# Weight gates of two MLP blocks moved to VectorE, and three small reorderings around the stages of a transformer layer

**Trace summary.** The page is one execution under the profiler, slowest core; times in us unless marked ns, Lnnn a source line. Parts: engine busy times, 40 slices in busy tenths (PEclk is TensorE's granted clock), DMA queues, the critical chain, the costliest instruction groups (busy, mean ns, idle before and its releaser), DMA issues.

```text
span 1673.5 us, 27837 instructions; the slowest of 8 cores (1667.3 to 1673.5 us)
## 1 busy us (share of the span) xinstructions
PE 1559.6 (93%) x9084; PEld 784.9 (47%) x9084; DVE 843.5 (50%) x1229; ACT 576.9 (34%) x1000; POOL 412.4 (25%) x236
## 2 busy tenths in 40 slices
PE   0189999998999999989999999999999999999997
PEld 0045444445677775435444444444444444444443
DVE  0067787775878684465233333333333333333346
ACT  1045264335889894016211111111111111111145
POOL 1000045432001000130404431444134413441220
PEclk9989999999999999999999999999999999999999
DMA  9999978766667957755533546454645364536623
GB/s 172 188 250 262 169 123 140 120 82 98 113 114 118 186 102 162 149 72 85 75 64 52 78 73 101 60 77 66 101 66 79 58 101 72 79 52 101 102 75 152
DMA packets 90402, 183.74 MB, mean 110 GB/s; under 512 B 3858, under 2 KB 62994, under 8 KB 86802
## 3 DMA queue, kind: packets, MB, share of 16 engines
q0 software_dynamic: 78640, 142.65, 56.2%
q1 hardware_dynamic: 11620, 39.31, 6.8%
HBM read 316.20 MB, written 8.39 MB: 194 GB/s over the span
## 4 chain that ended last, share of the span: by engine, by line
PE 78%; DMA 9%; DVE 6%; issue 3%; ACT 2%; POOL 0%; POOLq 0%; DVEq 0%; ACTq 0%; SPq 0%
PE psum L284 76%; DMA arena<-w_ada 6%; DVE arena L291 3%; PE psum L288 1%; DVE arena L645 1%; DMA arena<-x_own 1%; DMA arena<-w 1%; ACT arena L429 1%; DMA arena<-x_oth 1%; DVE arena L432 1%; POOL arena L291 0%; POOLq L141 0%; ACT arena L647 0%; ACT arena L649 0%; DVE arena L297 0%
## 5 line engine op out<-in xcount | busy, mean ns | idle before, releaser
L284 PE MATMUL psum<-arena 128*128 128x512 bf16 (+3 forms) x8404 | 1527.8, 346 | 96.0 <-DMA arena<-w_ada 74.2
L284 PEld LDWEIGHTS psum<-arena 128*128 128x128 bf16 (+1 forms) x8404 | 744.3, 100 | 848.7 <-issue 143.4
L291 DVE TENSOR_TENSOR arena<-psum,arena 128x512 f32<-128x512 f32 (+2 forms) x594 | 403.6, 716 | 621.0 <-PE psum L284 575.4
L291 POOL TENSOR_TENSOR arena<-arena 128x2048 bf16<-128x2048 bf16 (+1 forms) x102 | 306.7, 3021 | 344.3 <-DMA arena<-w 240.4
L1149 ACT ACTIVATE arena<-psum 128x512 f32<-128x512 f32 x128 | 75.3, 588 | 656.8 <-PE psum L284 656.8
L893 ACT ACTIVATE arena<-psum 128x768 bf16<-128x768 f32 x288 | 223.6, 810 | 34.8 <-PE psum L284 28.0
L291 DVE TENSOR_TENSOR arena<-arena 128x256 f32<-128x256 f32 (+3 forms) x159 | 115.4, 727 | 36.3 <-DMA arena<-w 17.8
L281 POOL DMA_DIRECT2D arena<-w_ada x48 | 34.5, 719 | 384.4 <-PE psum L284 136.1
L392 ACT ACTIVATE arena<-arena 128x2048 bf16<-128x2048 f32 x26 | 49.6, 1909 | 204.9 <-DVE arena L291 100.0
L819 DVE SCALAR_TENSOR_TENSOR arena<-arena 128x1024 f32<-128x1024 bf16 x94 | 117.4, 1277 | 0.2 <-DMA arena<-bgate 0.2
L281 POOL DMA_DIRECT2D arena<-w x24 | 25.4, 1060 | 247.7 <-PE psum L284 219.0
(11 more groups left out here) (52 smaller groups left out, 276.1 us busy)
## 6 DMA issues: line engine op xcount, KB each, us to landing
arena<-w_ada POOLq DMA_DIRECT2D x48, 1024.0 KB, 15.2
arena<-w POOLq DMA_DIRECT2D x24, 2048.0 KB, 18.5
arena<-x_own SPq DMA_DIRECT2D x16, 1024.0 KB, 16.5
arena<-w_in POOLq DMA_DIRECT2D x7, 2048.0 KB, 21.6
arena<-w POOLq DMA_DIRECT2D x8, 1536.0 KB, 14.3
arena<-x_oth SPq DMA_DIRECT2D x8, 1024.0 KB, 12.0
out<-arena SPq DMA_DIRECT2D x16, 512.0 KB, 2.7
arena<-w_out POOLq DMA_DIRECT2D x3, 2048.0 KB, 23.8
```

Source lines behind the costliest of these rows:

```text
L284: S.add('pe', lambda e, o_=out, l=lhsT, r=rhs, a=start, b=stop, kw=kw: e.matmul(o_, lhsT=l, rhs=r, start=a, stop=b, **kw), reads=reads, wr ...
L291: S.add(eng, lambda e, o_=out, a=in0, b=in1, op=op: e.tensor_tensor(out=o_, in0=a, in1=b, op=op), reads=reads, writes=writes)
```

**Old kernel.**

| profile before | |
|---|---|
| span of the slowest core (7) / the same execution's time | 1673.5 us / 1675.04 us |
| spans of the eight cores | 1667.3 to 1673.5 us |
| granted TensorE clock, mean per core | 0.987 to 0.992 |
| busy: PE / DVE / ACT / POOL | 1559.6 (93%) / 843.5 (50%) / 576.9 (34%) / 412.4 (25%) us |
| chain that ended last | PE 78%, DMA 9%, DVE 6%, issue 3%, ACT 2% |
| POOL multiplications of 128x2048 and smaller, L291 | x102, 3021 ns mean |
| DVE multiplications and additions of 128x512 and smaller, L291 | x594, 716 ns mean |
| exponentials of attention on ACT, L893 | x288, 810 ns mean |
| store of half an output tile, 512 KB | x16, 2.7 us to landing |

**Computes.**

```python
def hybrid_layer(x, ctx, ...):        # x (4, 2048, 2048), ctx (4, 256, 2048); per-sample shifts, scales and gates
    h = modulate(rmsnorm(x, g1), sh1, sc1)
    q, k, v, u = split_proj(h @ w_in)                  # 12 query heads, 4 key/value heads, 4 Fourier groups
    q = apply_axial_rope(rmsnorm(heads(q, 12), q_g), tabs)
    k = apply_axial_rope(rmsnorm(heads(k, 4), k_g), tabs)
    attn = latent_attention(q, k, v, kc, vc)           # over 256 context and 2048 latent keys
    four = fourier_mix(u, w_f)                         # Re(2-D DFT) per group of 128 channels, then w_f
    x = x + gt1 * (jnp.concatenate([attn, four], axis=-1) @ w_out)
    h2 = modulate(rmsnorm(x, g2), sh2, sc2)
    a = jax.nn.relu(h2 @ w1)                           # 2048 -> 8192
    x = x + gt2 * ((a * a) @ w2)                       # 8192 -> 2048
    return rmsnorm(x, final_norm_g)
```

**Modification.** All four gates of the first and of the last w2 block are on VectorE; those of the first are put one by one behind the first four tiles of the output projection's column block 2. The second group of small Fourier weights goes into bank 5. Of the 8 transposed pairs, three are put behind tile 5, three behind tile 6 and the last two ahead of the projection of tile 7. The last output tile is scaled and stored in quarters from two queues, and the last partial sum of its statistics goes into the logarithm by another order of adding (the last change holds for all 8 tiles).

```diff
@@ -847,11 +847,12 @@
         def fourier():
             tb = 'ps%d' % TBANK
             for n, (src, sk) in enumerate(((cc_t, 'ccm'), (sc_t, 'scm'))):
+                wb = (TBANK, 5)[n]
                 for g in range(4):
-                    mm(PS(TBANK)[:, g * 128:(g + 1) * 128], src, wf_t[:, g, :], True, True, [sk, 'wfm'], [tb])
+                    mm(PS(wb)[:, g * 128:(g + 1) * 128], src, wf_t[:, g, :], True, True, [sk, 'wfm'], ['ps%d' % wb])
                     if g < 3:
                         yield 'open'
-                copy('dve', wcs[:, n * 4:(n + 1) * 4, :], PS(TBANK).rearrange("p (g d) -> p g d", g=4), [tb], ['wcs'])
+                copy('dve', wcs[:, n * 4:(n + 1) * 4, :], PS(wb).rearrange("p (g d) -> p g d", g=4), ['ps%d' % wb], ['wcs'])
                 yield
             n = 0
             for hq in range(2):
@@ -1025,10 +1026,10 @@
             if part == 2:
                 gate_w2(b)
 
-        def gate_w2(b):
+        def gate_w2(b, js=range(4)):
             s = b % 2
-            for j in range(4):
-                tt('dve' if b == NB - 1 and j >= 2 else 'pool', W2C[s][j], W2C[s][j], GT2, ALU.mult, ['w2s%d' % s] + ['gt5_%d' % i for i in range(4)], ['w2g%d_%d' % (s, j)])
+            for j in js:
+                tt('dve' if b in (0, NB - 1) else 'pool', W2C[s][j], W2C[s][j], GT2, ALU.mult, ['w2s%d' % s] + ['gt5_%d' % i for i in range(4)], ['w2g%d_%d' % (s, j)])
 
         for t in range(2, 8):
             dma('sp', ACC[t], x_own[t * 128:(t + 1) * 128, :], 'acc%d' % t, writes=ACCK(t))
@@ -1091,6 +1092,8 @@
             for t in range(8):
                 bank = pe_i[0] % 3
                 pe_i[0] += 1
+                if cb == 3 and t == 7:
+                    norm2_flip(0, range(6, 8))
                 for mc in range(16):
                     mm(PS(bank), mixT[:, mc, t * 128:(t + 1) * 128], wsl[mc][0], mc == 0, mc == 15,
                        ['mixT_%d' % t, wsl[mc][1]], ['ps%d' % bank])
@@ -1101,9 +1104,11 @@
                 ca = slice(cb * 512, (cb + 1) * 512)
                 tt('dve', TMPE[tm], PS(bank), GT1[:, ca], ALU.mult, ['ps%d' % bank, 'gt2_%d' % cb], ['tmpE%d' % tm])
                 tt('dve', ACC[t][:, ca], ACC[t][:, ca], TMPE[tm], ALU.add, ['tmpE%d' % tm, 'acc%d_%d' % (t, cb)], ['acc%d_%d' % (t, cb)])
+                if cb == 2 and t < 4:
+                    gate_w2(0, (t,))
                 if cb == 3:
-                    if t >= 5:
-                        norm2_flip(0, (range(0, 2), range(2, 5), range(5, 8))[t - 5])
+                    if t in (5, 6):
+                        norm2_flip(0, (range(0, 3), range(3, 6))[t - 5])
                     n2[t] = norm2_stats(t)
                     if 1 <= t <= 4:
                         norm2_x(t - 1, n2[t - 1])
@@ -1118,7 +1123,6 @@
                 load_w2(0, 0)
             if cb == 1:
                 load_wo(3)
-                load_w2(0, 1)
             if cb == 2:
                 load_w1(0)
         OLDR = ['abt0_0', 'abt0_1', 'abt1_0', 'abt1_1', 'wcs', 'ccm', 'scm', 'wfm']
@@ -1169,12 +1173,16 @@
                 hs = slice(h * 1024, (h + 1) * 1024)
                 S.alias('fl%d' % h, ['wb1'])
                 tt('dve', FL[:, hs], ACC[t][:, hs], FGB[:, hs], ALU.mult, ACCK(t)[2 * h:2 * h + 2] + ['fgb'], ['fl%d' % h])
-            S.add('act', lambda e: e.mul(out=FL[:, 0:1024], in_=FL[:, 0:1024], mul=stat[:, c + 2:c + 3]), reads=['st%d' % (c + 2)], writes=['fl0'])
-            S.add('dve', lambda e: e.tensor_scalar(out=FL[:, 1024:2048], in0=FL[:, 1024:2048], scalar1=stat[:, c + 2:c + 3], scalar2=None, op0=ALU.mult),
-                  reads=['st%d' % (c + 2)], writes=['fl1'])
-            for h in range(2):
-                hs = slice(h * 1024, (h + 1) * 1024)
-                dma('sp', out_d[t * 128:(t + 1) * 128, hs], FL[:, hs], 'out%d_%d' % (t, h), reads=['fl%d' % h], writes=['outd%d_%d' % (t, h)])
+            for q in range(4):
+                qs = slice(q * 512, (q + 1) * 512)
+                if q % 2:
+                    S.add('act', lambda e, qs=qs: e.mul(out=FL[:, qs], in_=FL[:, qs], mul=stat[:, c + 2:c + 3]), reads=['st%d' % (c + 2), 'fl%d' % (q // 2)], writes=['fq%d' % q])
+                else:
+                    S.add('dve', lambda e, qs=qs: e.tensor_scalar(out=FL[:, qs], in0=FL[:, qs], scalar1=stat[:, c + 2:c + 3], scalar2=None, op0=ALU.mult),
+                          reads=['st%d' % (c + 2), 'fl%d' % (q // 2)], writes=['fq%d' % q])
+            for q in range(4):
+                qs = slice(q * 512, (q + 1) * 512)
+                dma('act' if q % 2 else 'sp', out_d[t * 128:(t + 1) * 128, qs], FL[:, qs], 'outq%d' % q, reads=['fq%d' % q], writes=['outq%d' % q])
 
         def stageB(bs, t, cp):
             banks = [4 + (bn_i[0] % 2) * 2, 5 + (bn_i[0] % 2) * 2]
@@ -1232,19 +1240,25 @@
                     n_ = cp * 2 + q
                     hs = slice(n_ * 512, (n_ + 1) * 512)
                     c_ = (c2, c2 + 1, c2 + 2, c3)[n_]
+                    if n_ == 3:
+                        S.add('act', lambda e, c=c, c3=c3: e.activation(out=stat[:, c3 + 1:c3 + 2], in_=stat[:, c:c + 1], func=AF.Identity, scale=1.0 / D, bias=EPS),
+                              reads=['st%d' % c], writes=['st%d' % (c3 + 1)])
+                        S.add('act', lambda e, t=t, c_=c_, hs=hs: e.activation(out=JH[:, hs], in_=ACC[t][:, hs], func=AF.Square, accum_out=stat[:, c_:c_ + 1]),
+                              reads=[ACCK(t)[n_]], writes=['junkH', 'st%d' % c_])
+                        continue
                     S.add('act', lambda e, t=t, c_=c_, hs=hs: e.activation(out=JH[:, hs], in_=ACC[t][:, hs], func=AF.Square, accum_out=stat[:, c_:c_ + 1]),
                           reads=[ACCK(t)[n_]], writes=['junkH', 'st%d' % c_])
                     if n_:
                         in0, k0 = (stat[:, c2:c2 + 1], 'st%d' % c2) if n_ == 1 else (stat[:, c:c + 1], 'st%d' % c)
                         S.add('act', lambda e, c=c, c_=c_, in0=in0: e.activation(out=stat[:, c:c + 1], in_=in0, func=AF.Identity, bias=stat[:, c_:c_ + 1], scale=1.0),
                               reads=[k0, 'st%d' % c_], writes=['st%d' % c])
-            S.add('act', lambda e, c=c: e.activation(out=stat[:, c + 1:c + 2], in_=stat[:, c:c + 1], func=AF.Ln, scale=1.0 / D, bias=EPS),
-                  reads=['st%d' % c], writes=['st%d' % (c + 1)])
+            S.add('act', lambda e, c=c, c3=c3: e.activation(out=stat[:, c + 1:c + 2], in_=stat[:, c3:c3 + 1], func=AF.Ln, scale=1.0 / D, bias=stat[:, c3 + 1:c3 + 2]),
+                  reads=['st%d' % c3, 'st%d' % (c3 + 1)], writes=['st%d' % (c + 1)])
             S.add('act', lambda e, c=c: e.activation(out=stat[:, c + 2:c + 3], in_=stat[:, c + 1:c + 2], func=AF.Exp, scale=-0.5),
                   reads=['st%d' % (c + 1)], writes=['st%d' % (c + 2)])
             fin.append((t, c))
         finish_last(*fin.pop(0))
-        S.add('sp', None, reads=['outd%d_%d' % (t, h) for t in range(8) for h in range(2)])
+        S.add('sp', None, reads=['outd%d_%d' % (t, h) for t in range(7) for h in range(2)] + ['outq%d' % q for q in range(4)])
         S.emit(nc, st)
     return nc
 
```

**Outcome.** The edit saved 0.84% of the run time.

The changed kernel took 1665.16 us, the median of four runs (1664.35 to 1666.08); the kernel before took 1677.60 us in the four runs beside it. The ratio is 0.9916, with a 95% interval from 0.9887 to 0.9945. The profiled execution of the changed kernel has a span of 1662.5 us on its slowest core (4), against 1673.5 us (core 7) before.

What follows compares the result with a forecast made beforehand. The prediction took TensorE, busy 93% of the span, to bound the kernel, with the change acting on its few waits. Its terms summed as 7.5 + 6 + 1.5 + 1 + 0.5 = 16.5 us, giving 1661 us, range 1656 to 1668.

Steps and rivals of the forecast that it cites:

- the rival: Product-in-PSUM run: GpSimd's burst slows any VectorE work there, or gates are late; some 6 us wait stays, 1677 us.
- First gates: First w2 block's gates on VectorE: the 6.0 us wait and 1.7 us slow start behind it go; 7.5 us gain.
- The second Fourier bank: Between the two Fourier groups: the 6.2 us copy wait goes, part returns; 5 us plus 1 us of clock.
- Transposes ahead of the last projection tile: Ahead of the MLP: earlier transposes remove about 1.5 us, 1.0 in listed waits, the rest in waits for ScalarE.
- The last block's gates: Last w2 block without GpSimd: removes at most core 7's 1.6 us, not shown by other cores read; 1 us.
- The last tile in quarters: Last output tile: trades a 1.15 us multiplication for two smaller ones on ScalarE; 0.5 us gain.
- The whole chip giving less clock to a busier TensorE: Strongest way to no gain: one per cent of TensorE's 1560 us gives back 15.6 us; 1677 us; no separate chance.
- The smaller loss: Gates take 4.2 us on VectorE alone too, leaving waits of some 5 us; 1666 us; no separate chance.
- the two last terms: Last block's gates without GpSimd, 1 us, and last output tile in quarters, 0.5 us.

**Why the prediction was right, and which terms were not.**

The main cause, shown: four GpSimd multiplications of 128x2048 had held up one VectorE addition of 128x512, which took 14.67 us in place of 0.7. TensorE ran out of free PSUM banks behind it, waited 6.0 us and then ran at half clock for 3 to 6 us, by core. With the four gates on VectorE the stretch from the last w_out load to the first w1 load fell from 35.7 to 27.2 us (medians of the cores). With that edit alone the kernel took 0.9938 of the time before (0.9896 to 0.9981), and the whole change took 0.9916 of it: 1677.6 us became 1665.2.

Why the gates held VectorE up was also shown. With the gates left on GpSimd, and the product of the output projection kept in PSUM so that the addition reads only one operand from SBUF, each VectorE operation beside them took 0.7 us, the stretch was 27.2 us again, and the ratio was 0.9931 (0.9900 to 0.9963). So the rival, that the burst or its place was at fault, falls. In the kernel before, the product ahead of the long addition, which reads PSUM and SBUF and writes SBUF, took 0.69 us beside the same gates, so writing to SBUF was not at fault either. In the MLP blocks of the kernel before, additions from PSUM and SBUF ran beside the same gates unhindered, 1.29 us for two:

```profile
805.70 16.26 POOL L291 TENSOR_TENSOR arena<-arena 128x2048 bf16<-128x2048 bf16 x4 [15.39 <-DMA arena<-w]
814.23 1.29 DVE L291 TENSOR_TENSOR arena<-psum,arena 128x512 f32<-128x512 f32 x2 [20.76 <-PE psum L284]
```

The Trainium skill, page "SBUF — State Buffer", section "Who interferes with whom", says that a VectorE instruction with two SBUF inputs contends with a GpSimd instruction that reads SBUF, and one with at most one SBUF input outside the 2-port modes does not; these runs agree in both halves.

Point by point, what was forecast and what was measured:

- **First gates, 7.5 us forecast, 8.5 us measured** (35.7 to 27.2; per core 7.7 to 9.1). Right in mechanism: a wait of 6.0 us that goes on every core, and the slow start behind it. The lost clock was forecast as 1.7 us from 19 matmuls that took 5.83 us. Windows of the kernel before, core 7, behind the wait (fields after the comma: PE, PEld, DVE, ACT, POOL busy, then the granted clock, the share of the DMA engines and GB/s):

```profile
724.40:726.40 2.00, 1.95 (x5) 0.73 (x6) 1.89 (x3) 0.00 (x0) 0.00 (x0) 0.50 0.00 0
726.40:728.40 2.00, 2.00 (x8) 0.74 (x7) 1.39 (x3) 0.00 (x0) 0.00 (x0) 0.69 0.00 0
728.40:734.00 5.60, 5.60 (x27) 2.54 (x26) 2.09 (x4) 0.00 (x0) 0.00 (x0) 1.00 0.00 0
```

  The two windows at 0.50 and 0.69 lose 1.0 and 0.6 us. The forecast took this price from core 7, where it is lowest: on the other cores the half clock lasted longer behind the wait and cost up to 3.0 us, which is the 1.0 us that the forecast was short. A gate alone on VectorE took 2.2 us and not the 2.9 forecast, which changed nothing, as both fit.

- **The second Fourier bank, 6 us forecast with what comes back, 6.0 us measured.** Right in size. Before, TensorE stood 6.2 us between two groups of float32 matmuls for one copy of VectorE of 0.63 us, queued there behind the rotary embedding's operations, and then ran at half clock (1.2 GHz). In the changed kernel it goes on, and waits 1.8 us for the bank of the last query projection, as forecast. Timelines of the kernel before (core 7) and of the changed one (core 4):

```profile
393.62 0.63 DVE L297 CAST arena<-psum 128x512 bf16<-128x512 f32 x1
394.65 8.27 PE L284 MATMUL psum<-arena 128*128 128x128 f32 x52 [6.22 <-DVE arena L297]
...
395.25 0.99 PE L284 MATMUL psum<-arena 128*128 128x384 bf16 x9 [1.76 <-DVE arena L291]
```

  So the waits give 4.4 us and not the 5 forecast, and about 1.6 us are clock, against 1 forecast. Behind the long wait three windows of 2 us had a clock of 0.50, 0.50 and 0.66; behind the short one it stayed at 1.00 on this core and on five others, and fell on two. With the change made but both groups in one bank, the copy wait returned at 6.1 us. The stretch from the first exponential to the last w_out load measured 313.8 us in the four kernels with one bank (mean of 32 cores) and 307.8 us in the two with two (mean of 16). The total times alone do not resolve this term: with one bank the changed kernel took 0.9946 of the time before (0.9921 to 0.9972), with two 0.9916 (0.9887 to 0.9945).

- **Transposes ahead of the last projection tile, 1.5 us gain forecast: the step that failed.** They gained nothing. I counted 1.5 us for the short waits that go (2.2 us in total) and nothing for the one that comes: five pairs of columns are now transposed back to back into four banks, and the last pair needs the bank of the first of the five, whose second half ScalarE had evacuated only late. Timeline of the changed kernel, core 4, evacuations on VectorE (L1067) and ScalarE (L1070), VectorE's product and addition of tile 6 (L291), and TensorE:

```profile
754.53 1.19 DVE L1067 TENSOR_SCALAR arena<-psum,arena 128x512 bf16<-128x512 bf16 x2 [1.10 <-PE psum L284]
...
755.64 0.68 DVE L291 TENSOR_TENSOR arena<-psum,arena 128x512 f32<-128x512 f32 x1
...
756.43 0.69 DVE L291 TENSOR_TENSOR arena<-arena 128x512 f32<-128x512 f32 x1
...
757.04 0.54 DVE L1067 TENSOR_SCALAR arena<-psum,arena 128x512 bf16<-128x512 bf16 x1
757.73 0.78 ACT L1070 ACTIVATE arena<-psum,arena 128x512 bf16<-128x512 bf16 x1 [0.89 <-DVE arena L1067]
...
758.75 0.61 PE L288 MATMUL psum<-arena 128*128 128x128 bf16 x8 [2.16 <-ACT arena L1070]
```

  VectorE and ScalarE take turns, since every evacuation writes the same key of the program's dependences (`mixT`), and VectorE has the two operations of tile 6 to do in between. So the evacuation of the pair in question ends at 758.51 us, TensorE waits 2.16 us, and then runs at half clock for most of the next 4 us. Windows of the same core behind the wait:

```profile
759.20:761.20 2.00, 2.00 (x8) 0.71 (x6) 1.11 (x3) 0.46 (x1) 0.00 (x0) 0.51 0.00 0
761.20:763.20 2.00, 2.00 (x7) 0.79 (x6) 1.22 (x3) 2.00 (x2) 0.00 (x0) 0.64 0.00 0
```

  With the old order of the transposes put back into the changed kernel, the stretch from the first w1 load to the second block's w2 load measured 48.4 us on three cores and 50.0 on five; with the new order it is 48.5 us on two and 50.2 us on six. The lower value is that of the cores whose clock did not fall, so a gain of 1.5 us would have shown as 50.0 and 51.7 us with the old order. At equal clock the new order costs 0.1 to 0.2 us. As it also meets the clock's fall more often (14 of 16 cores against 15 of 32, at 1.7 us each), it costs 0.8 us on average by these few profiles. That it provokes the fall is likely and not shown: behind the same wait of 2.2 us two cores of the changed kernel kept a clock of 1.00.

- **The last block's gates, 1 us forecast: nothing on most cores, about 0.2 us on average.** The stretch between the second block's w2 load and the first addition of the last stage is 821.2 us in the median of each of the six profiles, with the last gates on VectorE alone (four gates in 8.89 us) or shared. But TensorE waited 1.0 to 1.7 us for GpSimd's last gate on 4 of the 24 cores with shared gates (three in the kernel before, one in that with the product in PSUM), where the last weights landed late, and on none of the 24 cores with the gates on VectorE. The three cores of the kernel before lost 1.4 to 1.8 us in the stretch. I had seen one of them and taken a load's late landing in one execution for a property of the kernel. No run isolates the edit.

- **The last tile in quarters, 0.5 us forecast, 0.2 us measured** (61.43 to 61.27, medians of the cores). ScalarE's two quarters take 1.34 us against 1.15 us for its half, and the tail ends as before with a transfer's latency. Only the trace shows this; the total times don't resolve it.

- **The rivals.** The whole chip giving less clock to a busier TensorE (1677 us forecast for it) did not happen: the mean granted clocks are 0.989 to 0.993, against 0.987 to 0.992 before. The smaller loss, gates that take 4.2 us on VectorE alone too and leave waits of some 5 us, was forecast at 1666 us, and the measured 1665.2 us lies on it by chance: a gate took 2.2 us and no such wait was left. The time alone would have confirmed the wrong story.

The measured stages add up to 6.0 + 8.5 - 0.8 + 0.2 + 0.2 = 14.1 us; the ratio of 0.9916 is also 14.1 us of 1677.6, and the medians differ by 12.4 us. That the two agree to 0.1 us is partly luck, since the ratio's interval spans 9 to 19 us. The forecast sum was 16.5 us. What is missing from it is the transposes (1.5 forecast, 0.8 lost) and 1.1 us of the two last terms, less the 1.0 us more of the first gates. Beside this, TensorE waited 0.4 to 6.4 us for a weight load in the MLP on one to three cores in five of the six profiles (none in that of the kernel before), which cost such a core up to 8.7 us, and the slowest core sets the time. What delays these loads is not known; they are late with the gates on GpSimd and with the first gates on VectorE alike.

**What to carry to other kernels.**

When a short VectorE operation takes many times its usual length, look at what GpSimd does beside it and count the operands that VectorE reads from SBUF. Either keep one operand in PSUM (here as good as moving the work) or give the work to VectorE, if it fits between its operations. Before moving matmuls or transposes ahead, follow the bank that the last of them needs back through the evacuations in the order of their engines, with the other work queued there; and price a wait of TensorE with the slower clock that can follow it (here 1.6 to 3.0 us behind waits of 2.2 and 6.0 us).

**What the runs showed of the hardware that was not expected.**

One VectorE addition waited through nearly four GpSimd instructions. It began at 709.02 us, during the first of four gates that took 16.23 us, 4.06 us each, and ended at 723.69 us, 0.5 us after the last of them; it was not let in between two gates. At the last block of the same kernel the engines did alternate, two gates each:

```profile
1598.23 12.30 POOL L291 TENSOR_TENSOR arena<-arena 128x2048 bf16<-128x2048 bf16 x2 [16.57 <-DMA arena<-w]
```

VectorE's two took 8.40 us in the same place. Strict turns, beginning with VectorE and with the lengths of each engine alone (2.2 and 4.06 us), give 2.2 + 4.06 + 2.2 = 8.5 us for VectorE and 2.2 + 4.06 + 2.2 + 4.06 = 12.5 us for GpSimd, close to the 8.40 and 12.30 us measured. The Trainium skill, page "SBUF — State Buffer", section "Who interferes with whom", calls the contention for the shared ports an exclusive lock, and the same page's section "Summary: rules for kernel authors" says that the instruction that issues second is blocked until the first finishes. The last block agrees, while the 14.67 us are longer than one instruction explains. What decides whether VectorE gets its turn stays open.
